# Expert weights in four adjacent rows per partition, in 2 MiB transfers from two engines' queues

**Profiler page.** The page is one execution under the profiler, slowest core; times in us unless marked ns, Lnnn a source line. Parts: engine busy times, 40 slices in busy tenths (PEclk is TensorE's granted clock), DMA queues, the critical chain, the costliest instruction groups (busy, mean ns, idle before and its releaser), DMA issues.

```text
span 1069.8 us, 12819 instructions
## 1 busy us (share of the span) xinstructions
PE 974.4 (91%) x4992; PEld 424.4 (40%) x4992; DVE 258.2 (24%) x504; ACT 102.3 (10%) x160; POOL 16.6 (2%) x25
## 2 busy tenths in 40 slices
PE   8999999999999898988979798988989798988987
PEld 7675534343434242424334242424333242424332
DVE  2564432222212112212121121212121121122122
ACT  2432210001000100001000100010000100010001
POOL 1000011000000000000000000000000000000000
PEclk9999999999999999999999999999999999999998
DMA  9972789999999999999999999999999999999994
GB/s 318 397 300 99 290 315 391 399 424 423 421 421 418 422 422 421 420 421 422 423 422 419 421 422 422 420 422 421 422 422 420 422 422 422 420 421 421 422 421 170
DMA packets 71673, 421.09 MB, mean 394 GB/s; under 512 B 10850, under 2 KB 13538, under 8 KB 25188
## 3 DMA queue, kind: packets, MB, share of 16 engines
q1 hardware_dynamic: 65040, 414.21, 94.2%
q10 hardware_dynamic: 6612, 6.59, 2.0%
HBM read 419.73 MB, written 1.05 MB: 393 GB/s over the span
## 4 chain that ended last, share of the span: by engine, by line
PE 66%; DMA 31%; ACT 1%; SPq 1%; issue 1%; DVE 1%; DVEq 0%; POOL 0%
PE bank L496 65%; DMA ring<-in_w_up 30%; ACT work L468 1%; SPq L280 1%; PE bank L779 1%; DMA x<-in_x 0%; PE bank L506 0%; PE bank L765 0%; DVE x L1149 0%; DVE work L842 0%; DVEq L76 0%; ACT work L362 0%; POOL rstd L338 0%; PE bank L636 0%; DVE hn L837 0%
## 5 line engine op out<-in xcount | busy, mean ns | idle before, releaser
L496 PE MATMUL bank<-ring,work 128*64 128x512 f32 (+1 forms) x3200 | 743.6, 596 | 83.5 <-DMA ring<-in_w_up 58.8
L496 PEld LDWEIGHTS bank<-ring,work 128*64 128x64 f32 (+1 forms) x3200 | 252.9, 139 | 542.0 <-issue 541.8
L496 PE MATMUL bank<-work 128*32 128x32 f32 (+4 forms) x624 | 75.5, 299 | 2.5 <-POOL work L326 1.8
L1096 DVE TENSOR_SCALAR work<-bank 128x512 f32<-128x512 f32 x32 | 22.1, 692 | 217.0 <-PE bank L496 217.0
L1122 DVE COPY work<-bank 128x512 f32<-128x512 f32 x16 | 11.1, 692 | 253.1 <-PE bank L496 253.1
L496 PEld LDWEIGHTS bank<-work,hn 128*128 128x128 f32 x544 | 62.0, 192 | 13.7 <-issue 13.0
L496 PE MATMUL bank<-work,hn 128*128 128x128 f32 x544 | 65.3, 278 | 0.0
L496 PEld LDWEIGHTS bank<-work 128*32 128x32 f32 (+3 forms) x624 | 37.4, 139 | 43.2 <-issue 41.2
L1128 DVE TENSOR_TENSOR x<-bank,x 128x512 f32<-128x512 f32 x64 | 44.3, 692 | 11.7 <-PE bank L496 11.7
L1111 DVE TENSOR_SCALAR work<-bank 128x512 f32<-128x512 f32 x32 | 22.1, 692 | 97.9 <-PE bank L496 97.9
L496 PE MATMUL bank<-work,ring 128*128 128x256 f32 x192 | 42.4, 382 | 0.0
(11 more groups left out here) (133 smaller groups left out, 240.4 us busy)
## 6 DMA issues: line engine op xcount, KB each, us to landing
ring<-in_w_gate SPq DMA_DIRECT2D x127, 1024.0 KB, 24.0
ring<-in_w_up SPq DMA_DIRECT2D x127, 1024.0 KB, 26.6
ring<-in_w_down SPq DMA_DIRECT2D x109, 1024.0 KB, 26.6
ring<-in_w_down SPq DMA_DIRECT2D x32, 512.0 KB, 23.7
ring<-in_w_in SPq DMA_DIRECT2D x4, 2048.0 KB, 21.8
ring<-in_w_out SPq DMA_DIRECT2D x2, 2048.0 KB, 22.0
work<-in_w_down ACTq DMA_DIRECT2D x6, 512.0 KB, 6.9
ring<-in_w_in SPq DMA_DIRECT2D x2, 1024.0 KB, 10.2
```

What stands on the lines that cost most here:

```text
L496: return pe.matmul(o, l, r, start=first, stop=last)
L1096: dve.tensor_scalar(by_row(gt, h), in_rows(bank[h][:]), LIMIT, None, ALU.min)\
```

**Old kernel.**

| what | before |
|---|---|
| time, median of 3 | 1072.59 us (1071.52 to 1073.04) |
| the profiled execution's own time | 1071.61 us |
| its span in the profile | 1069.8 us |
| PE busy | 974.4 us (91%) |
| DVE / ACT busy | 258.2 us / 102.3 us |
| DMA queue of SyncE | 65040 packets, 414.21 MB, 94.2% of 16 engines |
| PE idle in the body that ended with a weight transfer | 58.8 us (w_up), 19.5 us (w_gate) |

**Task.**

```python
logits = (t @ w_r + b_r)
top_logit, top_e = lax.top_k(logits, TOP_K)          # TOP_K = 4
gate = jax.nn.softmax(top_logit, axis=-1)
...
def expert_block(args):
    xb, e = args
    gt = jnp.minimum(xb @ w_g[e] + b_g[e], SWIGLU_LIMIT)
    up = jnp.clip(xb @ w_u[e] + b_u[e], -SWIGLU_LIMIT, SWIGLU_LIMIT)
    act = (up + 1.0) * (gt * jax.nn.sigmoid(SWIGLU_ALPHA * gt))
    return act @ w_d[e] + b_d[e]
...
out = jax.ops.segment_sum(ys, row_tok, num_segments=N + 1)[:N]
```

**Modification.** A chunk pair becomes a unit. The rows of a matrix are now spread so that a partition holds four adjacent rows (16 KB); a unit of 2 MiB is half a matrix of one expert and fills two slots with one transfer. The order of slots is changed to make the two halves of a unit neighbours, and a unit waits until both of its slots are free. SyncE loads the first expert of each pair; ScalarE's queue loads the second, except for the first 16 chunks of pair 0. ScalarE's loop over pairs is unrolled, and it issues its units at three places in a pair's steps: after the sigmoid the w_down units of this pair, after the turned activations the w_gate units of the next, and after the copy of the down product the w_up units of the next. The waits of TensorE are changed to go by units. The small inputs that go with the weights' rows are laid out for four rows in the same way.

```diff
+NEAR = 4
+UNITS = RING // 2
...
-        landed = [sem(f"landed{s}") for s in range(RING)]
+        landed = [sem(f"landed{u}") for u in range(UNITS)]
...
         def slot_of(i, j):
-            return (FRONT + CPP * i + j) % RING
+
+            q = CPP * i + j
+            return (FRONT + q // 4 * 4 + q % 2 * 2 + q % 4 // 2) % RING
...
-        def expert_rows(w, c):
-
-            return w.rearrange("(q p r) n -> p q r n", p=P, r=ROWS)[:, c // ROWS]
-
-        def chunk(pair, j):
+        def expert_rows(w, c, rows=ROWS):
+
+            return w.rearrange("(q p r) n -> p q r n", p=P, r=NEAR)[:, c // NEAR, c % NEAR:c % NEAR + rows, :]
...
+        def freed(eng, p, q, blocked):
+
+            if blocked and q < RING:
+                blocks = (q // 4 * 4 + q % 2 * 2 + q % 4 // 2 + FRONT - RING) // 2 + 1
+                if blocks > 0:
+                    eng.wait_ge(ring_read, AHEAD + 2 * blocks)
+            else:
+                eng.wait_ge(ring_read, AHEAD + p * CPP + q + BACK)
...
+        def fill_group(eng, p, i, g, experts, src, kept=(), blocked=False):
+
+            if row_by_row(CPP * i + g + 2):
+                for e in experts:
+                    fill_half(eng, p, i, g + e, src)
+                for r in range(ROWS):
+                    for e in experts:
+                        fill_row(eng, p, i, g + 2 + e, r, src)
+                return
+            for e in experts:
+                halves = [g + e + h for h in (0, 2) if CPP * i + g + e + h not in kept]
+                if len(halves) == 2:
+                    fill_unit(eng, p, i, g + e, src, blocked)
+                for j in halves[:len(halves) % 2]:
+                    fill_half(eng, p, i, j, src, blocked)
+
+        def fill_unit(eng, p, i, j, src, blocked=False):
+
+            freed(eng, p, j + 2, blocked)
+            slot = slot_of(i, j)
+            eng.dma_start(ring[:, slot:slot + 2].rearrange("p s r n -> p (s r n)"),
+                         src(j, NEAR).rearrange("p r n -> p (r n)")).then_inc(landed[slot // 2], 16)
...
             with sp.Fori(1, BODIES) as n:
                 for i in range(2):
-                    load(n, i, n * 2 + i)
+                    load_pair(n, i, n * 2 + i, (0,))
...
+            def second_experts(group):
+
+                pair, g = group // 6, group % 6 * 4
+                if pair < PAIRS:
+                    fill_group(act, pair, pair % 2, g, (1,), lambda j, rows: chunk(pair, j, rows),
+                               kept_aside if pair < 2 else ())
+
+            def pair_steps(n, i, pair, loads):
                 p = n * 2 + i
                 act.wait_ge(sem("gt_ready"), p * 2 + 2)
                 act.wait_ge(sem("gated"), AHEAD + p)
                 act.activation(sg, gt, ACT.Sigmoid, scale=ALPHA).then_inc(sem("sg_ready"), 1)
+                for g in range(4, 6) if loads else ():
+                    second_experts(6 * p + g)
...
+                for g in range(6, 8) if loads else ():
+                    second_experts(6 * p + g)
                 act.wait_ge(sem("half_done"), p * 3 + 3)
                 act.copy(yy[:, 0:HALF], bank[4][:]).then_inc(sem("y0_ready"), 1)
+                for g in range(8, 10) if loads else ():
+                    second_experts(6 * p + g)
...
+            for pair in range(PAIRS):
+                pair_steps(pair // 2, pair % 2, pair, True)
             over = overflowed(act)
-            with act.Fori(0, BODIES) as n:
-                for i in range(2):
-                    pair_steps(n, i, n * 2 + i)
```

More of the change, by code:

```diff
@@ L186, in landed_at @@
         def landed_at(n, i, j):
-            turns = (FRONT + CPP * i + j) // RING + (slot_of(i, j) >= FRONT)
-            return 16 * turns + n * (16 * 2 * CPP // RING)
+            unit = (CPP * i + j) // 4 * 2 + j % 2
+            return 16 * (unit // UNITS + 1) + n * (16 * CPP // UNITS)
         BACK = FRONT - RING + 1
@@ L199, in hybrid_hgrn2_pool_moe, with chunk @@
                  (33, (work[:, 3072:4096], work[:, 4096:5120])), (40, (work[:, 5120:6144], spare)))
-        def expert_rows(w, c):
-            return w.rearrange("(q p r) n -> p q r n", p=P, r=ROWS)[:, c // ROWS]
-        def chunk(pair, j):
+        def expert_rows(w, c, rows=ROWS):
+            return w.rearrange("(q p r) n -> p q r n", p=P, r=NEAR)[:, c // NEAR, c % NEAR:c % NEAR + rows, :]
+        def chunk(pair, j, rows=ROWS):
             w = A[("w_gate", "w_up", "w_down")[j // (2 * QUARTERS)]]
             c = ROWS * (j % (2 * QUARTERS) // 2)
-            return expert_rows(w[0, pair * 2 + j % 2], c)
+            return expert_rows(w[0, pair * 2 + j % 2], c, rows)
         def load_aside(eng, k):
@@ L214, in load_aside @@
                 eng.dma_start(rows[c], chunk(j // CPP, j % CPP)[:, c, :]).then_inc(sem(f"aside_in{k}"), 16)
+        kept_aside = [j for j, _ in aside]
         def from_aside(eng, k):
@@ L222, in from_aside @@
                 ins = eng.tensor_copy(ring[:, slot_of(0, j), c], rows[c])
-            ins.then_inc(landed[slot_of(0, j)], 16)
+            ins.then_inc(sem(f"aside_moved{k}"), 1)
         def aside_used(eng, k):
-            j = aside[k][0]
-            eng.wait_ge(landed[slot_of(0, j)], landed_at(0, 0, j))
+            eng.wait_ge(sem(f"aside_moved{k}"), 1)
         def w_out_half(s):
@@ L249, in in_rows, with fill_half, fill_row @@
         def in_rows(a):
-            return a.rearrange("p (q k r) -> p q r k", r=ROWS, k=P)
+            return a.rearrange("p (q k r) -> p q r k", r=NEAR, k=P)
         def lvl(b, half):
             return b.rearrange("p (n two h) -> p n two h", two=2, h=half)
+        def freed(eng, p, q, blocked):
[5 more added lines that the diff above has]
+                eng.wait_ge(ring_read, AHEAD + p * CPP + q + BACK)
+        def fill_half(eng, p, i, j, src, blocked=False):
+            freed(eng, p, j, blocked)
+            slot = slot_of(i, j)
+            eng.dma_start(ring[:, slot].rearrange("p r n -> p (r n)"),
+                         src(j, ROWS).rearrange("p r n -> p (r n)")).then_inc(landed[slot // 2], 16)
+        def fill_row(eng, p, i, j, r, src):
+            if r == 0:
+                freed(eng, p, j, False)
+            eng.dma_start(ring[:, slot_of(i, j), r],
+                          src(j, ROWS)[:, r, :]).then_inc(sem(f"last_row{r}_{j % 2}"), 16)
+        def fill_group(eng, p, i, g, experts, src, kept=(), blocked=False):
[14 more added lines that the diff above has]
+            freed(eng, p, j + 2, blocked)
+            slot = slot_of(i, j)
+            eng.dma_start(ring[:, slot:slot + 2].rearrange("p s r n -> p (s r n)"),
+                         src(j, NEAR).rearrange("p r n -> p (r n)")).then_inc(landed[slot // 2], 16)
         block = ctx.enter_context(nc.Block())
@@ L274, in _, with load_pair, src @@
                 sp.dma_start(w_out_half(s), w_out[:, 4 * h:4 * h + 4, :]).then_inc(sem(f"front_in{s}"), 16)
[L276 to L299, removed]
+            for i in range(2):
+                for g in range(0, CPP, 4):
+                    fill_group(sp, i, i, g, (0, 1) if i == 0 and g < RING else (0,),
+                               lambda j, rows: chunk(i, j, rows), kept_aside, i == 0)
+            def load_pair(n, i, pair, experts):
+                def src(j, rows):
                     w = A[("w_gate", "w_up", "w_down")[j // (2 * QUARTERS)]]
-                    c = ROWS * (j % (2 * QUARTERS) // 2)
                     e = sp.snap(pair * 2 + j % 2)
-                    src = expert_rows(w[0, e], c)
-                    sp.wait_ge(ring_read, AHEAD + p * CPP + j + BACK)
-                    fill(i, j, src)
+                    return expert_rows(w[0, e], ROWS * (j % (2 * QUARTERS) // 2), rows)
+                for g in range(0, CPP, 4):
+                    fill_group(sp, n * 2 + i, i, g, experts, src)
             with sp.Fori(1, BODIES) as n:
                 for i in range(2):
-                    load(n, i, n * 2 + i)
+                    load_pair(n, i, n * 2 + i, (0,))
             over = overflowed(sp)
@@ L314, in _ @@
                         for i in range(2):
-                            load(c * BODIES + n, i, n * 2 + i)
+                            load_pair(c * BODIES + n, i, n * 2 + i, (0, 1))
             for t in range(T):
@@ L369, in _ @@
             dma(hnorm[:], A["hgrn_norm_g"].rearrange("o p -> p o"), "rest_in")
[L370 to L373, removed]
+            dma(g2[:].rearrange("p (q r) -> p q r", r=NEAR),
+                A["norm2_g"][0].rearrange("(q p r) -> p q r", p=P, r=NEAR), "rest_in")
+            dma(router[:].rearrange("p (q r) e -> p q r e", r=NEAR),
+                A["router_w"][0].rearrange("(q p r) e -> p q r e", p=P, r=NEAR), "rest_in")
             dma(rbias[:], A["router_b"].to_broadcast([P, E]), "rest_in")
@@ L441, in _ @@
                     act.wait_ge(sem("norm2_rstd"), t + 1)
-                    act.activation(hn[:, t, :].rearrange("p (q r k) -> p q r k", r=ROWS, k=P), in_rows(x[:, t, :]), ACT.Copy,
```

(26 more changed lines are left out.)

**Outcome.** New time over old: 1.0018, so close to no change.

In 20 runs each the changed kernel takes 1073.64 us (1071.64 to 1076.06) where the kernel before takes 1071.66 us (1070.26 to 1073.19): a ratio of 1.0018, with a 95% interval of 1.0011 to 1.0025. It is slower by about 2 us. The profiled execution's span is 1072.4 us, against 1069.8 us.

What follows compares the result with a forecast made beforehand. Weight transfers were taken to bound the kernel, bytes over rate plus idling near the start: 1072.6 - 12 (rate) + 3 (start) = 1063.6 us. The range was 1053 to 1076 us, with faster at 0.68.

Steps and rivals of the forecast that it cites:

- Rate: Body, about 187 to 1043 us: 16 KB packets reach up to 428 GB/s from 421, saving 7 to 14 us, 12 likeliest.
- a line through 3.3 KB and 8 KB packets: DMA packets: 131 ns at 3.3 KB and 311 ns at 8 KB leave about 10 ns fixed per packet.
- The queue does not run dry: After the start: the queue is some 20 us deep, longer than ScalarE's delay of one or two groups.
- bytes over rate and the idle time near the start set the end: Whole kernel: weight bytes over transfer rate, plus what the engines idle near the start, fix the end time.
- two queues out of step: All 16 pairs: SyncE runs ahead, DMA idles about 0.8 us each, larger packets bring nothing, 1087.6 us; any slower outcome 0.20.
- Neither coarser waits matter: Body: neither coarser waits nor TensorE work matter; a pair needs 51.92 us of TensorE, stretched to 59.65 us by weights.
- Start: Pair 0: second-expert chunks wait for ScalarE's sigmoid, SyncE's units for second halves; about 1 MiB goes late, 3 us lost.
- The sum: Whole kernel: 1072.6 us, minus 12 for rate, plus 3 for the start, gives 1063.6 us.

**Why the prediction was wrong.**

**Measured cause.** The larger packets and transfers gained what was forecast, 11.6 us, and the change lost 14.2 us elsewhere, most of it by the second queue: two queues bring the weights out of the order in which they are used, and fill the ring more slowly at the start. When the last w_up was in, 415.07 MB had been moved instead of 412.56 MB. With the last pair's transfers alone put back into SyncE's queue the kernel took 1068.32 us instead of 1073.64 us, and with all of them in one queue 1065.05 us, 0.9931 of the kernel before. The second queue alone, added to the kernel before, took 1083.46 us where that took 1072.08 us.

**Rate: right.** The prediction put the body at up to 428 GB/s and the gain at 12 us, from a line through 3.3 KB and 8 KB packets. Measured are 426.5 GB/s against 420.7, and 11.6 us. The gain comes with the packets and transfers, not with the second queue: one queue with the large units keeps 426 GB/s, two queues with the small chunks have 420 GB/s. The Trainium skill, "DMA: Bandwidth & Descriptors", section "Why small descriptors are slow (HBM only)", states a fixed overhead for each packet. The trace is in line with it, with 5.8 GB/s gained from 8 KB to 16 KB. Whether 16 KB packets or half as many transfers do it was not separated.

**"The queue does not run dry": right, and not the question.** The prediction asked only whether the DMA engines would stay busy, since bytes over rate set the end. They did: their share is 1.01 in the body of every kernel. But busy engines can be moving bytes that nobody waits for yet. The failed step is the sentence that bytes over rate and the idle time near the start set the end. Up to the last wait for w_up what counts is the bytes that were moved *by then*, and with two queues 2.5 MB of w_down are among them: 2.51 MB / 426.5 GB/s = 5.9 us. From about 1021 us to the last landing of w_up at 1033.07 us SyncE's queue moved 2.29 MB of w_down beside the w_up unit that TensorE waited for. In the middle of the run early bytes are not lost, since a later product needs them. At the end nothing follows that could give them back. The run with only the last pair put in order shows just that, 5.3 us saved.

**Why the queues come apart.** The prediction named two queues out of step as the strongest rival, but gave it the wrong mechanism, a full ring with idle engines. SyncE issues each unit as soon as its slots are free. ScalarE reaches its issues only between its own steps: in the last pair its first w_up unit goes out 6.4 us after SyncE's (1000.95 and 994.52 us). With both queues full the engines serve them alike. Over whole pairs each queue has half of the weights to bring, so equal totals would say nothing; in the 10 us from 600 to 610 us of the changed kernel (packets, MB, share of 16 engines):

```profile
q10 hardware_dynamic: 149, 2.15, 50.4%
q1 hardware_dynamic: 147, 2.15, 50.4%
```

So the queue that is ahead is not held back for the other, and a unit of the late one is slowed by units that are needed later: w_up lands 18.0 us after its issue in SyncE's queue and 23.6 us after it in ScalarE's (medians). The Trainium skill, "DMA: Bandwidth & Descriptors", section "Queues, rings and completion order", states that each DMA engine goes round between the queues that have work, packet by packet; the trace agrees, with 2.15 MB for each in these 10 us. By that rule the order of use could have been doubted before the run.

**"Neither coarser waits matter": wrong by 3 us.** TensorE waits for 4 MiB at once, so after the last wait stand 64 matmuls instead of 48, 10.86 us instead of 7.42 us. With that one group brought and waited for in halves the two-queue kernel took 1070.74 us, 0.9994 of the kernel before instead of 1.0018. In the body coarser waits cost nothing, as forecast: a pair takes 58.9 us, its 25.17 MB at 427 GB/s. On one queue the same halves gave 1062.90 us; there the ratios (0.9927 and 0.9931) leave it open.

**Start: mis-sized, wrong cause.** The prediction gave 3 us, by the late w_down of the first pair. Measured are 2.23 MB fewer by 187 us, 5.2 us. Of these, 1.72 MB (4.0 us) are lost from 137 to 187 us; the other 0.5 MB, before 137 us, are within what two executions of the same code differ by. Giving those w_down units back to SyncE left the bytes by 187 us at 54.28 MB against 54.11 MB and the time at 1073.21 us. What counts is the second queue in the pairs after: from 137 to 187 us five kernels with two queues moved 15.83 to 16.05 MB, the one with small chunks among them, two kernels with one queue and large units 17.04 and 17.49 MB, the kernel before 17.75 MB. In the changed kernel ScalarE issues its first w_gate transfer of the second pair at 172.08 us, after its own work for the first pair, SyncE at 156.60 us. The remaining 0.3 to 0.7 MB would fit units that wait for their second slot; that is argued, not shown.

**The sum** was -12 + 3. In the two profiled executions it is -11.6 for the rate, +5.2 for the start, +5.9 for the order, +3.1 for the coarser wait: +2.6 us, with about +2 us in the medians. The prediction had no term for the order and none for the coarser wait.

**What to carry to other kernels.**

Where transfers are the bottleneck, busy DMA engines are not enough: count the bytes that must be moved before the last wait, and keep what is loaded in the order of use up to there. A second queue that is issued from an engine with work of its own comes apart from the first; in this kernel it brought no bandwidth, and cost 11.4 us with small chunks. Take the larger packets without it (here 0.7% faster than the kernel before), and keep the last transfers before the end small even when those of the body are large.

**What was not expected of the hardware.**

The granted TensorE clock is lower with the coarser waits, though TensorE is busy over 90% of the time. Over the profiled spans its mean is 0.98 for the changed kernel and 0.985 for one queue, and 0.996 where the chunks are small, on one queue or two. The changed kernel's busy time by stretch (the last three figures are granted clock, DMA share, GB/s):

```profile
592.00:600.00 8.00, 7.91 (x35) 2.27 (x33) 1.38 (x2) 0.00 (x0) 0.00 (x0) 1.00 1.00 424
600.00:610.00 10.00, 7.49 (x28) 2.55 (x30) 0.38 (x1) 0.00 (x0) 0.00 (x0) 0.83 1.01 429
```

A mean of 0.83 means that part of these 10 us ran at the lower of the two levels, 1.2 GHz, and the rest at 2.4 GHz; TensorE was idle for 2.5 us in them. Mostly it is hidden behind the wait for weights that follows. On the chain it is seen in the run with the last pair in order: the 64 matmuls after its wait took 12.45 us at a mean clock of 0.87 (973 to 986 us), where the changed kernel took 10.86 us, so that run may lose 1.6 us that the clock would give back.
